# Merge gates 2 to 7 of each branch computed by seven products in a stage of their own, ahead of the first attention

**Profile.** The page is one execution under the profiler, slowest core; times in us unless marked ns, Lnnn a source line. Parts: engine busy times, 40 slices in busy tenths (PEclk is TensorE's granted clock), DMA queues, the critical chain, the costliest instruction groups (busy, mean ns, idle before and its releaser), DMA issues.

```text
span 1330.3 us, 17488 instructions
## 1 busy us (share of the span) xinstructions
PE 1312.1 (99%) x6636; PEld 1072.0 (81%) x6636; DVE 680.8 (51%) x1285; ACT 575.5 (43%) x1106; POOL 352.0 (26%) x239
## 2 busy tenths in 40 slices
PE   8999999999999999999999999999999999999998
PEld 6788877888888778788888888888877888888887
DVE  6354655556522677786633435555557337435222
ACT  6355455553222577676422245555554223223210
POOL 4122212222434311130244512221211443213100
PEclk9999999999999999999999999999999999999999
DMA  6111112111111200000111211111001114422111
GB/s 214 63 41 41 46 36 57 52 32 52 49 48 32 67 30 16 17 20 21 52 52 32 81 61 33 51 51 42 32 24 41 48 40 167 140 81 70 58 40 40
DMA packets 25712, 72.18 MB, mean 54 GB/s; under 512 B 2808, under 2 KB 4728, under 8 KB 25504
## 3 DMA queue, kind: packets, MB, share of 16 engines
q1 hardware_dynamic: 25632, 71.09, 16.9%
HBM read 66.86 MB, written 4.23 MB: 53 GB/s over the span
## 4 chain that ended last, share of the span: by engine, by line
PE 90%; DVE 4%; ACT 3%; issue 1%; DMA 1%; POOL 1%; SPq 0%; ACTq 0%; DVEq 0%; POOLq 0%
PE ps L934 18%; PE ps L953 14%; PE ps L1290 13%; PE ps L1548 7%; PE ps L1528 6%; PE ps L1175 5%; PE ps L1342 5%; PE ps L1331 2%; PE ps L973 2%; PE ps L1112 2%; PE ps L1028 2%; PE ps L1260 2%; PE ps L1554 2%; PE ps L1406 2%; PE ps L1143 1%; PE ps L1234 1%
## 5 line engine op out<-in xcount | busy, mean ns | idle before, releaser
L728 POOL TENSOR_TENSOR w_lo<-stage,w_hi 128x1024 fp32r<-128x1024 f32 (+2 forms) x84 | 190.3, 2265 | 577.5 <-ACT w_hi L1598 577.5
L1598 ACT CAST w_hi<-stage 128x1024 fp32r<-128x1024 f32 (+2 forms) x92 | 91.3, 992 | 198.0 <-PE ps L934 125.9
L2148 DVE TENSOR_TENSOR pt_lo<-ps,pt_hi 128x512 fp32r<-128x512 f32 (+2 forms) x160 | 97.1, 607 | 80.6 <-ACT pt_hi L1962 40.3
L953 PE MATMUL ps<-h_hi,w_hi 128*128 128x512 f32 x272 | 110.3, 405 | 0.0
L934 PE MATMUL ps<-h_hi,w_hi 128*128 128x512 f32 x352 | 108.9, 391 | 0.7 <-POOL w_lo L728 0.7
L934 PE MATMUL ps<-h_lo,w_hi 128*128 128x512 f32 x352 | 108.5, 389 | 0.0
L934 PE MATMUL ps<-h_hi,w_lo 128*128 128x512 f32 x352 | 108.4, 389 | 0.0
L1290 PE MATMUL ps<-h_hi,w_hi 128*128 128x512 f32 x256 | 106.8, 417 | 0.0
L953 PE MATMUL ps<-h_hi,w_lo 128*128 128x512 f32 x272 | 106.2, 391 | 0.0
L953 PE MATMUL ps<-h_lo,w_hi 128*128 128x512 f32 x272 | 106.1, 390 | 0.0
L1290 PE MATMUL ps<-h_hi,w_lo 128*128 128x512 f32 x256 | 100.5, 392 | 0.0
(11 more groups left out here) (386 smaller groups left out, 3059.3 us busy)
## 6 DMA issues: line engine op xcount, KB each, us to landing
stage<-in_w_gates SPq DMA_DIRECT2D x24, 512.0 KB, 3.6
stage<-in_w_qkvg_a SPq DMA_DIRECT2D x19, 512.0 KB, 4.4
stage<-in_w_qkvg_c SPq DMA_DIRECT2D x16, 512.0 KB, 3.6
m<-in_x_tok SPq DMA_DIRECT2D x8, 512.0 KB, 6.4
stage<-in_w_branch SPq DMA_DIRECT2D x8, 512.0 KB, 3.7
y_plain<-in_x_tok SPq DMA_DIRECT2D x8, 512.0 KB, 3.7
stage<-in_w_pg SPq DMA_DIRECT2D x16, 256.0 KB, 3.0
out<-y_plain SPq DMA_DIRECT2D x16, 256.0 KB, 2.0
```

The lines of the kernel that those rows point to most:

```text
L728: nc.gpsimd.tensor_tensor(dst, stage[:, staged, 0:width], f32(hi), ALU.subtract).then_inc(w_ready, 1)
L953: done = mm(ps[:, half_bank(T), :], w[:, slot, k * P:(k + 1) * P], h[:, k, g * SEQ:(g + 1) * SEQ], start=k == 0 and part == 0, stop=k == K ...
L1598: nc.scalar.copy(dst, stage[:, staged, 0:width]).then_inc(w_hi_done, 1)
L2148: sub = lambda out, whole, hi: nc.vector.tensor_tensor(out, whole, f32(hi), ALU.subtract)
```

**Old kernel.**

| | before |
|---|---|
| time, median of 3 | 1331.66 us |
| profiled execution's own time (its span) | 1330.3 us |
| PE busy | 1312.1 us (99%), 6636 matmuls |
| DVE, ACT, POOL busy | 680.8, 575.5, 352.0 us |
| DMA | 72.18 MB, mean 54 GB/s |
| chain that ended last | PE 90%, DVE 4%, ACT 3% |
| L934 (chunks of whole blocks, merge gates among them) in that chain | 18% |
| L1331 and L1342 (branch blocks, branch pairs) in that chain | 2% and 5% |
| granted TensorE clock | 1.00 in every stretch that was read, the full 2.4 GHz |

**Task.**

```python
h = rms_norm(x, pre_g)
u = h @ w_in                      # the last 3 * 1024 columns are mg
...
gates = jax.nn.sigmoid(mg).reshape(b, s, 3, D_MODEL)
m = gates[:, :, 0] * (ya @ wa) + gates[:, :, 1] * (yb @ wb) + gates[:, :, 2] * (yc @ wc)
x = x + rms_norm(m @ w_out, post_g)
x = x + jax.nn.sigmoid(x @ w_pg) * (p_i @ w_pe)
```

**Patch.** Gate blocks 2 to 7 of the three branches, nine pairs, move out of the merges to a stage between the turning of the input and attention A. The first pair is computed plainly, as four half blocks that fill the time in which the input is turned. The other eight go by seven products, 7 x 12 = 84 matmuls in place of 96. ScalarE and GpSimd prepare the sums of each pair's weights one pair ahead, and ScalarE and VectorE, with GpSimd, prepare four sums of the state once. All 18 blocks are written to DRAM after their tanh, and each merge loads them back a row at a time. In the merges four branch blocks are plain and two pairs (one in merge 2) go by seven products; blocks 6 and 7 of merge 2 stay plain. Pairs 2 and 3 of merges 0 and 1 now write different PSUM banks.

```diff
-N_MERGE = [19, 42, 74]
-PAIRS = [range(1, KC // 2), range(1, KC // 2), range(1, KC // 2 - 1)]
+N_MERGE = [19, 36, 62]
+PLAIN = KC // 2
+PAIRS = [range(2, KC // 2), range(2, KC // 2), range(2, KC // 2 - 1)]
...
+GATE_PAIRS = [(b, p) for b in range(3) for p in range(1, KC // 2)]
+N_PAIRS = len(GATE_PAIRS) - 1
+GATES_STORED = 2 * (N_PAIRS + 1)
+GATE_RING = [2, 3, 6, 7, 4, 5, 0, 1]
+P1, P2, P3, P6, P7, P5, P4 = range(7)
+QUARTERS = [(0, 0), (1, 1), (0, 1), (1, 0)]
 
...
+            def load_gate_row(b, f):
+
+                sp.wait_ge(merged, LEAD + b * KC + f - 1)
+                sp.dma_start(s_row(f % 2), gate_scratch[b * KC + f]).then_inc(row_in[f % 2], 16)
...
+            def load_gate_pair(J):
+                b, p = GATE_PAIRS[J + 1]
+                pair = w_gates[b * KC + 2 * p:b * KC + 2 * p + 2].rearrange("a p n -> p a n")
+                sp.dma_start(G_RAW[J % 2].rearrange("p (a n) -> p a n", a=2), pair).then_inc(gw_in[J % 2], 16)
+
...
+            def store_gate(pair, part):
+                (b, p), (df, g) = GATE_PAIRS[pair], part
+                o = 4 * pair + QUARTERS.index(part) if pair else 2 * g + df
+                sp.wait_ge(g_tanh, o + 1)
+                sp.dma_start(gate_scratch[b * KC + 2 * p + df][:, g * SEQ:(g + 1) * SEQ], G_OUT[o % 2]) \
+                    .then_inc(o_stored[o % 2], 16)
...
+                a11, a12, a21, a22 = [raw_w[:, q * SEQ:(q + 1) * SEQ] for q in range(4)]
+                (hi, lo), (hi22, lo22) = G_A1[J % 2], G_A22[J % 2]
+                pool.wait_ge(gw_hi_done, 3 * J + 3)
+                nc.gpsimd.tensor_tensor(lo, raw_w[:, 0:TOK], f32(hi), ALU.subtract).then_inc(gw_step, 1)
+                pool.wait_ge(gw_hi_done, 3 * J + 4)
+                nc.gpsimd.tensor_tensor(lo22, a22, f32(hi22), ALU.subtract).then_inc(gw_ready, 1)
+                pool.wait_ge(gw_ready, 2 * J + 3)
+                nc.gpsimd.tensor_tensor(a22, a21, a22, ALU.add).then_inc(gw_step, 1)
+                pool.wait_ge(gw_step, 4 * J + 2)
+                nc.gpsimd.tensor_tensor(a21, a11, a21, ALU.subtract).then_inc(gw_step, 1)
+                pool.wait_ge(gw_step, 4 * J + 3)
+                nc.gpsimd.tensor_tensor(a11, a22, a11, ALU.subtract).then_inc(gw_step, 1)
+                pool.wait_ge(gw_step, 4 * J + 4)
+                nc.gpsimd.tensor_tensor(a12, a12, a11, ALU.subtract).then_inc(gw_summed, 1)
+
...
+            def gate_sums_low(J):
+                pool.wait_ge(gw_hi_done, 3 * J + 5)
+                pool.wait_ge(gw_summed, J + 1)
+                for r in range(2):
+                    hi, lo = G_S[J % 2][r]
+                    done = nc.gpsimd.tensor_tensor(lo, G_RAW[J % 2][:, r * TOK:(r + 1) * TOK], f32(hi), ALU.subtract)
+                done.then_inc(gw_ready, 1)
...
+            def whole(row, half, g):
+                pool.wait_ge(h_ready, LEAD + QT * (g + 1))
+                cut = lambda part: part[:, half * QT + 2:half * QT + 4, g * SEQ:(g + 1) * SEQ]
+                nc.gpsimd.tensor_tensor(two(G_TEMPS[1][row]), f32(cut(h_hi)), f32(cut(h_lo)), ALU.add).then_inc(gt_whole, 1)
...
+            pool.wait_ge(x_sq, LEAD + TILES)
+            whole(0, 0, 0)
+            whole(1, 1, 0)
+            whole(2, 0, 1)
+            whole(3, 1, 1)
+            gate_sums_low(0)
+            for J in range(1, N_PAIRS):
+                gate_low_and_sums(J)
+                gate_sums_low(J)
+                if J == 1:
+                    spread_bias(0)
+            for k in range(2):
...
+                    pe.wait_ge(merged, LEAD + b * KC)
+                elif f in (1, KC - 1):
+                    pe.wait_ge(mg_tanh, LEAD + 2 * b + 2)
+                elif 1 < f < PLAIN:
+                    pe.wait_ge(merged, LEAD + b * KC + f - 1)
+                elif f == KC - 2:
+                    pe.wait_ge(merged, LEAD + b * KC + PLAIN)
...
+                base = pair_base(b, p)
                 pe.wait_ge(w_ready, LEAD + n + 1)
-                pair_product(slot, 0, plain_state(0, 0), 0).then_inc(product_done, 1)
-                pair_product(slot, HALF_K, plain_state(1, 0), 1).then_inc(product_done, 1)
-                if p == 1:
+                if p == PLAIN // 2:
...
             def merge_rest(b):
 
-                n, slot = N_MERGE[b], N_MERGE[b] % 2
-                merge_gate(b, 2, n + 3, 1 - slot, 0)
-                merge_branch(b, 1, n + 4, slot)
-                merge_gate(b, 3, n + 5, 1 - slot, 1)
+                n = N_MERGE[b]
+                for f in range(1, PLAIN):
+                    merge_branch(b, f, n + 2 + f, (n + f) % 2)
+                    if b == 0 and f == 1:
+                        pe.wait_ge(roped, LEAD + 2)
...
+                    pair_first(b, p, at, at % 2)
+                    pair_rest(b, p, at + 1, 1 - at % 2)
                 if KC // 2 - 1 not in PAIRS[b]:
-                    merge_branch(b, 6, n + 14, slot)
-                    merge_branch(b, 7, n + 15, 1 - slot)
+                    merge_branch(b, 6, n + 8, n % 2)
+                    merge_branch(b, 7, n + 9, 1 - n % 2)
...
+            def gate_product(J, product):
+
+                a, a22 = G_A1[J % 2], G_A22[J % 2]
+                (s2s4, s3s1) = G_S[J % 2]
+                (hi, lo), first, state = {P1: (a, 0, "11"), P2: (a, SEQ, "21"), P3: (s2s4, SEQ, "22"), P6: (s2s4, 0, 2),
+                                          P7: (s3s1, 0, 3), P5: (s3s1, SEQ, 1), P4: (a22, 0, 4)}[product]
+                gate_bank_free(7 * J + product)
+                if product == P1:
+                    pe.wait_ge(gw_ready, 2 * J + 3)
+                elif product == P3:
+                    pe.wait_ge(gw_ready, 2 * J + 4)
+                for c in range(QT):
+                    if J == 0 and product >= P6 and c % 2 == 0:
+                        pe.wait_ge(gt_ready, 4 * (c // 2) + G_ORDER.index(state) + 1)
+                    cols = slice(first + c * P, first + (c + 1) * P)
+                    for part, (w, h) in enumerate([(hi, 0), (hi, 1), (lo, 0)]):
+                        done = mm(ps[:, g_bank(J, product), :], w[:, cols], G_STATE[state][h][:, c, :],
+                                  start=c == 0 and part == 0, stop=c == QT - 1 and part == 2)
+                done.then_inc(g_done, 1)
 
...
+            plain_gate(1, 0, range(2))
             turn_x(6)
-            first_product("k", 0, range(2, 5))
+            plain_gate(1, 0, range(2, 5))
             turn_x(7)
-            first_product("k", 0, range(5, KC))
+            plain_gate(1, 0, range(5, KC))
+            plain_gate(0, 1, range(KC))
+            plain_gate(1, 1, range(KC))
+            for J in range(N_PAIRS):
+                for product in range(7):
+                    gate_product(J, product)
...
+            def gate_low_hi(J):
+                raw_w = G_RAW[J % 2]
+                act.wait_ge(gw_in[J % 2], 16 * (J // 2 + 1))
+                if J == 1:
+                    act.wait_ge(gt_ready, 8)
+                elif J:
+                    act.wait_ge(g_done, 7 * (J - 1))
+                nc.scalar.copy(G_A1[J % 2][0], raw_w[:, 0:TOK]).then_inc(gw_hi_done, 1)
+                nc.scalar.copy(G_A22[J % 2][0], raw_w[:, 3 * SEQ:4 * SEQ]).then_inc(gw_hi_done, 1)
+
...
+            def gate_state_hi(u, T):
+                act.wait_ge(gt_summed, 4 * u + [1, 3, 2, 4].index(T) + 1)
+                if T == 4:
+                    act.wait_ge(gt_ready, 4 * u + 3)
+                nc.scalar.copy(g_part(G_STATE[T][0], u), two(g_temp(u, T))).then_inc(gt_hi_done, 1)
...
+            def save_first(J):
+                act.wait_ge(g_done, 7 * J + 1)
+                if J < 2:
+                    act.wait_ge(gt_ready, 4 * J + 4)
+                else:
+                    act.wait_ge(g_added, 7 * (J - 1))
+                nc.scalar.copy(G_X[J % 2][0], ps[:, g_bank(J, P1), :]).then_inc(g_p1_saved, 1)
...
+            def quarter_out(J, i):
+                act.wait_ge(g_added, 7 * J + [1, 5, 6, 7][i])
+                gate_out(4 + 4 * J + i, g_bank(J, [P2, P5, P3, P4][i]))
...
+                gate_state_hi(0, T)
+            plain_gate_out(3)
+            for J in range(N_PAIRS):
+                save_first(J)
+                if J == 0:
+                    for T in G_ORDER:
+                        gate_state_hi(1, T)
+                if J + 1 < N_PAIRS:
+                    gate_low_hi(J + 1)
+                quarter_out(J, 0)
+                if J + 1 < N_PAIRS:
+                    gate_sums_hi(J + 1)
+                else:
+                    act.wait_ge(g_done, 7 * J + 4)
+                    split_w(N_A, 0, 1, free=True)
+                quarter_out(J, 1)
+                quarter_out(J, 2)
+                if J + 1 == N_PAIRS:
+                    act.wait_ge(g_done, 7 * J + 6)
+                    split_w(N_A + 1, 1, 1, free=True)
+                quarter_out(J, 3)
...
+            def whole(row, half, g):
+                cut = lambda part: part[:, half * QT:half * QT + 2, g * SEQ:(g + 1) * SEQ]
```

(134 more changed lines are left out.)

380 lines of the change are left out of this document (226 added, 154 removed).

**After the run.** Slower: a run takes 7.3% more time than it did.

The changed kernel takes 1428.74 us (median of four, 1426.6 to 1432.43) against 1331.88 us, a ratio of 1.0727 with a 95% interval of 1.071 to 1.0743. The profiled execution's span is 1424.8 us against 1330.3.

What follows compares the result with a forecast made beforehand. The prediction took TensorE to bound the kernel wherever the change acts: 1331.7 - 30.3 saved + 2.5 at the start + 2.5 in the merges = 1306.4 us, likeliest 1305.5, range 1300.5 to 1312 us.

Steps and rivals of the forecast that it cites:

- a matmul of 128x512 takes 389 ns, and the time follows the number of matmuls: Wherever the change acts: TensorE bounds the kernel, each gate chunk or pair product costs 389 ns, so time follows matmul count.
- the very window that the forecast used for its busy time: Merge 0: TensorE busy 50.00 of 50 us at full clock; VectorE, ScalarE and GpSimd busy 12 to 19 us.
- The saving: Gate pairs and branch blocks: net 78 fewer matmuls at 389 ns, 30.3 us, all of it on the path.
- 5 us in all: New waits allowed for: 2.5 us at the start and 2.5 us over the three merges.
- Preparing a pair fits closely in the merges, with 2.5 us allowed for waits: Merges: a pair's first part takes 5.5 us of ScalarE and GpSimd against 7.0 us of matmuls; 2.5 us allowed.
- A gate pair costs GpSimd about 13 us against 33 us of matmuls: New gate stage: GpSimd's work for a pair, estimated at about 13 us, against 33 us of matmuls.
- The state sums take some 25 us of VectorE and should fit: First gate pair: VectorE's state sums, some 25 us, should fit 33 us of plain halves and first products.
- At the start some 2.5 us for two additions ahead of the last tiles: Input: two more VectorE additions of about 1.2 us each ahead of the last tiles cost about 2.5 us.
- The other side: Slower case: waits of some 3 us at each of twenty blocks and parts, delayed stage, about 1340 us; slower: chance 0.04.

**Why the prediction was wrong.**

**What happened.** The change removes 78 matmuls, 17.7 us, and loses some 113 us in two places. The main cause is that TensorE now waits for operands that other engines prepare, where matmuls had covered that work before. The new gate stage is bound by the preparation of its operands and not by matmuls: it and the first products behind it take 237.7 us for 768 matmuls worth 174.3. The merges, stripped of the gate blocks, wait mostly for the preparation of the branch pairs: they take 170.8 us for matmuls worth 125. Together that is 109 of the 113 us. Of the stage's part, a ring between the DMA queue, ScalarE and GpSimd is the largest piece: with the gates' stores issued ahead of the next weight load the kernel took 1399.7 us in place of 1428.7. The 34 us that the stage still lost then stand at its start and are read from the trace; no run took them away. Of the merges' part, leaving the seven products out of them gave 34.4 us (1394.3 us) in spite of 30 more matmuls. About 8 us of their loss is something else: the output projection waits for VectorE's sum of the last block, 9.1 us with the pairs and 7.6 without.

**The step that failed first: a matmul of 128x512 takes 389 ns, and the time follows the number of matmuls.** 389 ns is the modelled length of one record, and records overlap. The kernel before issued 222 matmuls in 50 us of merge 0, in the very window that the forecast used for its busy time, and 470 in the 106.6 us of merge 2: 225 and 227 ns each. (In that window ScalarE was busy 11.3 us, not 12 or more, which changes nothing.) The saving was 17.7 us, not 30.3. Worse, every span of cover was taken 1.7 times too long: a gate pair of 84 matmuls is 19.1 us, not 33, and the 18 matmuls behind which the next part of a pair is prepared are 4.1 us, not 7.0. The saving put right alone moves the forecast from 1306 to 1319 us; the other 110 us are waits and the slower clock behind them, where it had allowed 5 us in all, and nothing in the stage. The Trainium skill, "Perfetto Trace Analysis", section "Identifying the Most-Contended Engine", says that TensorE's matmul busy share is not a good measure of how close a kernel is to roofline, because pipelined instructions look smaller in the trace. That the busy share misleads agrees with this trace; but here a record looks longer than its cost, 389 ns against 227 ns from one to the next.

**Preparing a pair fits closely in the merges, with 2.5 us allowed for waits.** By the forecast's own estimate the preparation takes 5.5 us, more than the 4.1 us of cover, so a part of a pair that has only this cover is late. Measured, the merges lost 8, 18.2 and 19.7 us. Another order of ScalarE's casts and VectorE's additions took 15.9 us off the kernel, and with no pairs the three merges took 140.9 us in place of 170.8 and lost 10 us in place of 46. In the kernel before, the 48 matmuls of a gate block (10.9 us) between the parts of a pair covered all this, and TensorE was busy for 317.5 of the 318.2 us of its merges; the 12 matmuls that a gate pair saves by seven products are worth 2.7 us.

**A gate pair costs GpSimd about 13 us against 33 us of matmuls.** GpSimd's busy time was foreseen well (13.5 us in a round of 25.1) and would fit 19.1 us too. What was missed is the order: the next load waits for GpSimd, the stores stand behind that load in one queue, the tanh waits for a store, and the next casts stand behind the tanh. TensorE is busy 84 to 88% of a round, GpSimd 54%, the others less, and still the round is 25.1 us. With the stores put ahead of the load, TensorE ran from 121 to 255 us, the end of the stage, without a gap, on the same work.

**The state sums take some 25 us of VectorE and should fit** behind 33 us of plain halves and first products. These are 84 matmuls, 19.1 us at 227 ns; and up to the first product that needs a sum of the weights there are 72, 16 us (34.6 to 51.0 us). GpSimd's low part of the weights' sums, behind its four additions for the state, was ready at 61.2 us, and VectorE's state of the second half at 68.4, where it was needed at 55. TensorE stood still for 10.2 us there and for 6.6 us at the second pair, whose preparation begins only when the state is ready. With the four additions moved from GpSimd to VectorE the wait for GpSimd went and one of 9.0 us for VectorE took its place, and the time, 1425.4 us, stayed within the uncertainty of 1428.7. That both chains are longer than their cover is shown; what the engines' slowing each other adds to the time stays open.

**At the start some 2.5 us for two additions ahead of the last tiles.** This cost nothing: TensorE waited 1.6 us for the input's low parts, before 1.8.

**The clock.** Nothing was allowed for it. TensorE had its full 2.4 GHz in every stretch read of the kernel before. Here, with standstills of 2 to 10 us, the mean of the gate stage fell to 0.90 and that of merges 1 and 2 to 0.93. The granted clock was 0.50, or 1.2 GHz, in 13 stretches of 3 to 10 us, 78.5 us in all, and TensorE was busy for 54.7 us of them. Matmuls then started 427 ns apart in place of 227 (62.37, 62.79, 63.22 us), so by an estimate from these rows the lower clock cost about 26 us. That is most of the 32.3 us by which TensorE's busy time, 1326.7 us, exceeds the 1312.1 us of before less the 17.7 saved. So gaps cost more than their own length. With the stores moved ahead, the clock was 1.00 again from 140 us to the end of the stage, and with that edit, the merges' new order and the moved sums together TensorE was busy 1311.8 us in place of 1326.7.

**The other side.** The forecast named it: without gate blocks each part of a pair waits for its weights, its row of gates or VectorE's additions, and the state sums delay the stage, some 1340 us. It had weights, additions and state sums right; the rows of gates held little back, as the kernel without pairs shows. Its price was low by 89 us. In part that is its own sum: 3 us at each of twenty places, added to 1331.7 - 30.3, make 1361 us before any delay of the stage. For the rest it held neither the ring nor the slow clock.

**What to carry to other kernels.**

Take the cost of a matmul from how many are issued in a stretch without gaps, not from the mean length of a record; all cover is measured in that unit. Before a large block of matmuls is moved, list what is prepared behind it: the work saved has to exceed the cover lost, and here 2.7 us a gate pair were bought with cover of 10.9 us a block. In a pipeline of several engines follow each buffer once around through every in-order queue; a store that stands behind a load which waits for the next step closes a ring that no busy share shows.

**What the runs showed of the hardware.**

VectorE and GpSimd slow each other when both read two operands from SBUF: a subtraction of 128x1024 on VectorE took 3.4 us beside GpSimd's additions and 1.2 us alone, and those additions took 3.4 us each where GpSimd's subtraction of that size takes 2.4 us alone. VectorE's `h_lo`, with one operand from PSUM, kept its 1.2 us beside a subtraction of GpSimd (two of them from 29.7 to 32.0 us). The Trainium skill, "SBUF — State Buffer", section "Who interferes with whom", says that a VectorE instruction with two SBUF inputs contends with a GpSimd instruction that reads SBUF, and that one with at most one such input, outside the modes in which it uses both of its ports, does not; the trace agrees with both halves.

A matmul of 128x512 with its weight load took 227 ns from one to the next at a granted clock of 1.00 and 427 ns at 0.50, while its own record says 389 ns in the first case.

A 256 KB store landed in a median of 2.7 us, but a tanh that needed a store issued right behind a 1 MB load started only 6.0 us after that store's issue (119.29 to 125.27).
